# Block compression of the cached keys and values: the pages become the moving operand, copied into columns first

**Trace summary.** How to read it: one execution, slowest core, us unless ns; L and a number is a source line. 1 busy time by engine, 2 the same in 40 slices (tenths; PEclk the granted TensorE clock), 3 DMA queues, 4 the chain that set the end, 5 groups by cost and what they waited for, 6 DMA issues and landing times.

```text
span 1816.8 us, 43051 instructions
## 1 busy us (share of the span) xinstructions
PE 1649.1 (91%) x19124; PEld 1210.1 (67%) x19124; DVE 383.6 (21%) x842; ACT 264.3 (15%) x606; POOL 137.5 (8%) x198
## 2 busy tenths in 40 slices
PE   7869999799999899999888699879997999999982
PEld 5668998577777688666557455469554569845541
DVE  2999002200000200556532110000000000000002
ACT  2001002100000011454530210100010100001011
POOL 0272000030000000203300100000000000000001
PEclk9989999899999999899998799999998999999997
DMA  7965555595457361659966399998999998989995
GB/s 226 239 173 162 188 188 209 154 382 182 132 219 269 125 132 63 263 186 296 332 153 243 143 357 395 390 391 319 356 342 402 382 398 318 338 307 361 395 390 197
DMA packets 274188, 485.94 MB, mean 267 GB/s; under 512 B 32880, under 2 KB 149498, under 8 KB 273368
## 3 DMA queue, kind: packets, MB, share of 16 engines
q1 hardware_dynamic: 244096, 396.72, 63.2%
q0 software_dynamic: 13120, 45.15, 7.1%
q10 hardware_dynamic: 16792, 41.35, 6.6%
HBM read 450.52 MB, written 40.98 MB: 271 GB/s over the span
## 4 chain that ended last, share of the span: by engine, by line
PE 47%; issue 44%; DMA 3%; ACT 3%; DVE 2%; ACTq 1%; another core or an unknown queue 1%; POOL 0%; POOLq 0%; DVEq 0%
PE ps L1549 15%; PE ps L1605 9%; PE ps L1699 5%; PE ps L1721 2%; DMA arena<-in_conv_w_pw 2%; PE ps L1886 2%; PE ps L1744 2%; PE ps L1805 1%; PE ps L1897 1%; PE ps L1953 1%; PE ps L1518 1%; PE ps L1801 1%; ACT arena L951 1%; PE ps L1836 1%
## 5 line engine op out<-in xcount | busy, mean ns | idle before, releaser
L1549 PE MATMUL ps<-arena 128*128 128x288 f32 x1216 | 303.0, 413 | 6.4 <-DMA arena<-in_conv_w_pw 4.6
L1549 PEld LDWEIGHTS ps<-arena 128*128 128x128 f32 x1216 | 234.8, 194 | 73.3 <-DMA arena<-in_conv_w_pw 5.1
L2099 PE MATMUL ps<-arena 128*32 128x256 f32 x4224 | 247.9, 387 | 20.5 <-DMA arena<-in_moe_w_up 19.4
L2099 PEld LDWEIGHTS ps<-arena 128*32 128x32 f32 x4224 | 136.0, 111 | 113.3 <-issue 30.2
L1605 PE MATMUL ps<-arena 64*64 64x128 f32 x4096 | 159.5, 312 | 19.0 <-DMA arena<-in_cmp_w 13.0
L1605 PEld LDWEIGHTS ps<-arena 64*64 64x64 f32 x4096 | 155.4, 248 | 22.9 <-DMA arena<-in_cmp_w 13.4
L2046 PE MATMUL ps<-arena 128*128 128x128 f32 x1408 | 159.3, 276 | 6.5 <-DMA arena<-in_moe_w_gate 6.5
L2046 PEld LDWEIGHTS ps<-arena 128*128 128x128 f32 x1408 | 159.0, 193 | 7.4 <-issue 7.4
L2133 PE MATMUL ps<-arena 128*32 128x256 f32 x2640 | 149.3, 380 | 13.5 <-DMA arena<-in_moe_w_down 13.5
L1466 DVE TENSOR_TENSOR arena<-arena,ps 64x256 f32<-64x256 f32 (+2 forms) x66 | 32.5, 492 | 499.5 <-ACT arena L1024 499.5
L2133 PEld LDWEIGHTS ps<-arena 128*32 128x32 f32 x2640 | 82.7, 109 | 75.7 <-DMA arena<-in_moe_w_down 20.0
(11 more groups left out here) (347 smaller groups left out, 1347.1 us busy)
## 6 DMA issues: line engine op xcount, KB each, us to landing
arena<-in_moe_w_gate SPq DMA_DIRECT2D x88, 1024.0 KB, 13.6
arena<-in_moe_w_up SPq DMA_DIRECT2D x88, 1024.0 KB, 12.3
arena<-in_moe_w_down SPq DMA_DIRECT2D x88, 1024.0 KB, 12.1
arena<-in_cache_kv SPq DMA_DIRECT2D x176, 256.0 KB, 5.5
arena<-in_cache_kv POOLq DMA_DIRECT2D x80, 256.0 KB, 7.3
xg_scratch<-arena POOLq DMA_DIRECT2D x26, 512.0 KB, 18.4
arena<-in_conv_w_pw SPq DMA_DIRECT2D x12, 1024.0 KB, 12.0
arena<-in_ffn_w_gate SPq DMA_DIRECT2D x11, 1024.0 KB, 12.1
```

The lines of the kernel that those rows point to most:

```text
L1549: ins = mm(dst, w[:, k, c * P:(c + 1) * P], rhs[:, k, :], start=(k == 0), stop=(k == KD - 1))
L2099: ins = mm(ps[quarter(j), bk, 0:2 * P], XeT[:, k, quarter(g)], pair[m][k], start=(k == 0), stop=(k == KD - 1), skip_group_check=True)
```

**Old kernel.**

- time, median of 3 (lowest, highest): 1816.61 us (1816.03, 1818.58)
- profiled execution: its time, its span: 1818.53 us, 1816.8 us
- TensorE busy: 1649.1 us, 91% of the span
- ScalarE busy: 264.3 us, 15%
- mean DMA rate over the span: 267 GB/s
- matmuls of the compression (L1605): 4096 instructions, busy 159.5 us, from 109.3 to 302.9 us

**Computes.**

```python
def compress(rows, pos_emb, w1, w2):
    B, L, KVH, dh = rows.shape
    nc = L // BLOCK
    blk = rows.reshape(B, nc, BLOCK, KVH, dh) + pos_emb[None, None, :, None, :]
    flat = jnp.transpose(blk, (0, 1, 3, 2, 4)).reshape(B, nc, KVH, BLOCK * dh)
    return jax.nn.silu(flat @ w1) @ w2
...
past = cache_kv[page_table].reshape(bs, past_len, PAGED_SLOTS, N_KV_HEADS, HEAD_DIM)
kc = compress(full[:, :nc * BLOCK, 0], cmp_pos[0], cmp_w1[0], cmp_w2[0])
vc = compress(full[:, :nc * BLOCK, 1], cmp_pos[1], cmp_w1[1], cmp_w2[1])
```

**Change tried.** Two sequences and one kind (keys or values) make a group: eight groups, first the four of keys, then the four of values. SyncE issues all pages, as 128 KB copies of one kind, eight to a half buffer, and each table entry is read for keys and again for values; a copy into a half buffer waits until ScalarE has emptied it. ScalarE copies each half buffer into contiguous columns (`sets`); the weights `w1c` are stationary and the columns move. The position term enters as one more column, so its matmuls and the transposes of the hidden sums go. The weights of keys are read before the compression, those of values over them during group 3.

```diff
-        def cmp_page(eng, name, dst, n, pg):
-
-            src = a["cache_kv"][bass.ds(pg, 1), :, 0:2].rearrange("g l s k d -> (g l) s (k d)")
-            eng.dma_start(dst[:, :, n, :], src).then_inc(sem(name), 16)
+        def cmp_page(eng, h, n, pg):
+
+            src = a["cache_kv"][bass.ds(pg, 1), :, GROUPS[h // 4][0]].rearrange("g l k d -> (g l) (k d)")
+            dst = staged[:, h % 4, n].rearrange("p k d -> p (k d)")
+            eng.dma_start(dst, src).then_inc(sem(f"staged{h % 4}"), 16)
...
-            weights(2, 8)
+            weights(2, RING)
+            for q in range(4):
+                first_weight(sp, 0, 1, q)
+            weights(RING, 7)
+            sp.wait_ge(sem("pt_in"), 16)
             sp.wait_ge(sem("vec_mm"), 1)
             sp.wait_ge(sem("prefix_mm"), KD)
-            for kvi in range(2):
-                sp.dma_start(w1d[64:, kvi], a["cmp_w1"][kvi].rearrange("(l d) h -> l d h", d=HD)).then_inc(sem("w1_in"), 16)
...
-            with sp.Fori(1, NB // 2, 1) as j:
-                for h, (name, dst) in enumerate([("cmp_inA", pageA), ("cmp_inB", pageB)]):
-                    pages = [page(j * (2 * NPG) + (h * NPG + n)) for n in range(NPG)]
-                    sp.wait_ge(sem("cmp_used"), j * 2 + (h - 1))
-                    for n, pg in enumerate(pages):
-                        cmp_page(sp, name, dst, n, pg)
-
-            sp.wait_ge(sem("cmp_used"), NB - 1)
+            for h in range(4 * NG):
+                b = GROUPS[h // 4][1] + h % 4 // 2
+                pages = [page(b * NPG + h % 2 * 8 + n) for n in range(8)]
+                if h >= 4:
+                    sp.wait_ge(sem("turned_in"), h - 3)
+                for n, pg in enumerate(pages):
+                    cmp_page(sp, h, n, pg)
+                if h == 3:
+                    weights(7, 8)
+
+            sp.wait_ge(sem("cmp_used"), NG - 1)
...
-            pages = [page(n) for n in range(NPG)]
-            for n, pg in enumerate(pages):
-                cmp_page(gp, "cmp_in0", pageA, n, pg)
...
+            def turn_half(h):
+
+                i, j = divmod(h, 4)
+                act.wait_ge(sem(f"staged{h % 4}"), (i + 1) * 8 * 16)
+                sc.activation(sets[i % 2][:, :, 32 * j:32 * j + 32], staged[:, h % 4].rearrange("p n k d -> p d (n k)"), ACT.Copy)\
+                  .then_inc(sem("turned_in"), 1)
...
+            for i in range(6):
+                hidden_act(i)
...
+                    turn_in(i + 2)
+                blocks_out(i)
...
-                        for kvi in range(2):
-                            ins = mm(ps[64 * kvi:64 * kvi + 64, 2 * (b % 2) + r, 0:P], x[rows, kvi, :, d],
-                                     w1d[rows, kvi, d, :], start=(d == 0), stop=(d == HD - 1), skip_group_check=True)
+                        n = COLS + (1 if r == 0 and i % 4 == 0 else 0)
+                        for half in range(2):
+                            out_rows = slice(64 * half, 64 * half + 64)
+                            ins = mm(ps[out_rows, bk + r, 0:n], w1c[rows, d, out_rows], sets[i % 2][rows, d, 0:n],
+                                     start=(d == 0), stop=(d == HD - 1), skip_group_check=True)
...
             hidden(0, 0, HD)
...
+            for i in range(1, 7):
+                hidden(i, 0, 32)
+                project(i - 1)
+                hidden(i, 32, 40)
...
+                hidden(i, 40, HD)
+            hidden(7, 0, 12)
+            project(6)
+            hidden(7, 12, 20)
...
+            hidden(7, 20, HD)
```

More of the change, by code:

```diff
@@ L191, in build @@
         phase()
[L192 to L205, removed]
+        w1c = take(HD, P)
+        w2 = take(2, HD)
+        chid = take(16)
+        FREE = cursor[0]
         xnat = take(3, D)
@@ L208, in build @@
         vrow = take(3, P)
[L209 to L213, removed]
+        cursor[0] = FREE
+        staged = take(4, 8, NKV, HD)
+        chd = take(2, 2, NKV, NBLK)
+        tprod = take(KD, TSN)
+        posn = take(2, HD, parts=64)
+        COLS, PITCH = 2 * NPG * NKV, 132
+        SETA = cursor[0]
+        sets = [take(HD, PITCH), view(0, HD, PITCH)]
+        assert FREE + 3 * D + 2 * D + 3 * P <= FREE + 4 * 8 * KVC and HD * PITCH <= RING * SLOT
+        GROUPS = [(kvi, b) for kvi in range(2) for b in range(0, NB, 2)]
+        NG = len(GROUPS)
+        pw2w = view(SETA, 4, KD, 256)
+        phase()
+        w1 = take(2, 32, P)
+        CB = FREE
+        cursor[0] = CB
         convo = take(3, D)
@@ L217, in build @@
         top_l0 = cursor[0]
-        assert top_l0 <= CB + 16448
+        assert top_l0 <= CB + 16448 and CB + 3 * D + 4 * T + KD * 240 <= SETA
         CC = ARENA // 4 - 3400
@@ L369, in build @@
         assert top_l0 + D <= C1
-        sizes = dict(l0=top_l0, cmp=top_cmp, pa=top_pa, moe=top_moe)
+        sizes = dict(l0=top_l0, pa=top_pa, moe=top_moe)
         assert max(sizes.values()) * 4 <= ARENA, (sizes, ARENA // 4)
@@ L482, in build, with first_weight @@
         PIECES = [(0, 512), (512, 1024), (1024, 1536), (1536, PAST + TSN), (PAST + TSN, PAST + TSN + WIN + TSN)]
-        def cmp_page(eng, name, dst, n, pg):
-            src = a["cache_kv"][bass.ds(pg, 1), :, 0:2].rearrange("g l s k d -> (g l) s (k d)")
-            eng.dma_start(dst[:, :, n, :], src).then_inc(sem(name), 16)
+        def cmp_page(eng, h, n, pg):
+            src = a["cache_kv"][bass.ds(pg, 1), :, GROUPS[h // 4][0]].rearrange("g l k d -> (g l) (k d)")
+            dst = staged[:, h % 4, n].rearrange("p k d -> p (k d)")
+            eng.dma_start(dst, src).then_inc(sem(f"staged{h % 4}"), 16)
+        def first_weight(eng, kvi, r, q):
+            src = a["cmp_w1"][kvi].rearrange("(l d) h -> l d h", d=HD)[:, 16 * q:16 * q + 16, :]
+            eng.dma_start(w1c[64 * r:64 * r + 64, 16 * q:16 * q + 16, :], src).then_inc(sem(f"w1_in{q}"), 16)
         def kv_unit(eng, page, pr, u):
@@ L578, in _ @@
                   .then_inc(sem("pw2_in"), 16)
-            sp.wait_ge(sem("cmp_used"), NB)
+            sp.wait_ge(sem("cmp_used"), NG)
             weights(8, START["wout"])
@@ L648, in page @@
                                      min_val=0, max_val=NPHYS - 1)
-            gp.wait_ge(sem("pt_in"), 16)
-            gp.wait_ge(slot_used, START["pw1"] + 2)
-            pages = [page(n) for n in range(NPG)]
-            for n, pg in enumerate(pages):
-                cmp_page(gp, "cmp_in0", pageA, n, pg)
             gp.wait_ge(sem("pw1_ev"), 4)
@@ L671, in _ @@
                 nc.gpsimd.tensor_tensor(accS, accS, prod, ALU.add).then_inc(sem("tail_acc"), 1)
-            gp.wait_ge(sem("cmp_used"), NB)
+            gp.wait_ge(sem("cmp_used"), NG)
             nc.gpsimd.tensor_copy(tail.rearrange("p c (b r) -> p c b r", b=NB), fullS[:, :, :, TS:])\
@@ L727, in _ @@
                 sc.activation(acc[:, c, :], hT[:, c, :], ACT.Square).then_inc(sem("norm_sq"), 1)
+            for q in range(4):
+                first_weight(act, 0, 0, q)
+            for kvi in range(2):
+                act.dma_start(w2[:, kvi, :], a["cmp_w2"][kvi]).then_inc(sem("w2_in"), 16)
+            for kvi in range(2):
+                act.dma_start(posn[:, kvi], a["cmp_pos"][kvi]).then_inc(sem("w2_in"), 16)
             norm(0, 7)
@@ L733, in _, with turn_in @@
                   .then_inc(sem("prefix_ev"), 1)
+            def turn_half(h):
[3 more added lines that the diff above has]
+                  .then_inc(sem("turned_in"), 1)
+            def turn_in(i):
+                if i % 4 == 0:
+                    act.wait_ge(sem("w2_in"), 4 * 16)
+                    sc.activation(sets[0][0:64, :, COLS], posn[:, i // 4], ACT.Copy)
+                for j in range(4):
+                    turn_half(4 * i + j)
             for u in range(4):
@@ L740, in _ @@
                 ins.then_inc(sem("gate_act"), 1)
-                if u == 0:
-                    act.wait_ge(sem("vec_mm"), 1)
-                    for kvi in range(2):
[L744 to L759, removed]
-                ins.then_inc(sem("ch_ready"), 1)
@@ L762, in blocks_out @@
[L762 to L785, removed]
+                if u == 1:
+                    turn_in(0)
@@ new lines, in hidden_act @@
+            def hidden_act(i):
+                kvi, b0 = GROUPS[i]
+                act.wait_ge(sem("cmp_used"), i + 1)
+                bk = 2 * (i % 2)
+                if i % 4 == 0:
+                    sc.activation(pbias[:, kvi:kvi + 1], ps[:, bk, COLS:COLS + 1], ACT.Copy).then_inc(sem("pb_ready"), 1)
+                    act.wait_ge(sem("pb_ready"), kvi + 1)
+                for r in range(2):
+                    h = ps[:, bk + r, 0:COLS].rearrange("p (s n k) -> p s k n", s=2, k=NKV)
+                    dst = chd[:, i % 2].rearrange("p s k (n r) -> p s k n r", r=2)[:, :, :, :, r]
+                    ins = sc.activation(dst, h, ACT.Silu, bias=pbias[:, kvi:kvi + 1])
+                ins.then_inc(sem("ch_ready"), 1)
@@ new lines, in blocks_out @@
+            def blocks_out(i):
+                kvi, b0 = GROUPS[i]
```

(134 more changed lines are left out.)

**Predicted.** SyncE's serial page work was to bound the compression: 269 us from 43 to 312 us, then landing 3, copy 2, matmuls 20, layer norm and projection 5, so pw2 near 342 us, 39 us later, taken as 35: 1852 us, range 1830 to 1868.

**After the run.** The kernel now needs 4.0% more time.

| | before | after |
|---|---|---|
| time, median (lowest, highest) | 1817.09 us (1816.03, 1818.58) | 1889.38 us (1886.77, 1891.62) |
| ratio to before, 95% interval | | 1.0397 [1.0379, 1.0415] |
| span of the profiled execution | 1816.8 us | 1889.9 us |
| first compression matmul, start of pw2 | 109.35, 303.22 us | 104.1, 375.56 us |
| granted TensorE clock in that stretch (share of full) | 0.99 | 0.76 |

The kernel is 72.3 us slower, and the second projection (pw2) starts 375.56 - 303.22 = 72.3 us later: the whole loss arises before pw2.

A forecast was written before the change was run, and what follows sets the result against it.

The forecast's parts named there:

- SyncE's serial page work, not TensorE, will bound the stage, and the time rises: Compression: SyncE's doubled, serial page work takes 269 us, TensorE idles some 12 us in each group of 33; slower 0.84.
- A page costs about 1.05 us, 269 us in all: SyncE, compression: table load 0.55 us plus issue with register moves and gaps about 0.5 us, for 256 pages.
- Pages cannot begin before about 43 us: Start of SyncE's page work: it must wait until the prefix transposes end near 43 us.
- Landing and the last copy 5 us, the last group with layer norm and projection 25 us: After the last page issue: landing 3 us, ScalarE's copy 2, group 7's matmuls 20, layer norm and projection 5.
- Thirty-nine us, cut to 35 because some issues may be cheaper: Total loss: pw2 near 342 us, 39 us after 303, taken as 35 us since some page issues may be cheaper.
- No more than a small gain in the matmuls' pace, same tile and width: TensorE, compression: as many matmuls of the same tile and moving width, so at most a small gain in pace.
- ScalarE's copies hide: Compression: ScalarE's copies hide in TensorE's idle time, some 12 us in each group of 33.
- The other side: pages cost under 0.65 us, and the kernel takes 1782 us: Compression: loads and issues overlap or are cheap, TensorE stays the bound, stage ends near 268 us; faster 0.12.
- If nothing else bound it, the first compression matmul would start near 93 us: Compression start: a shorter wait before the first matmul starts the stage near 93 us, ending it some 35 us earlier.

**Why the prediction was wrong in size and right in direction.**

Main cause: the change makes SyncE the bound of the compression. Every page is now issued twice, as keys and as values, and its table entry is read twice; SyncE does this serially in 1.17 us a page, 299 us for 256 page copies, and waits for no other engine meanwhile, where the 4096 matmul instructions of the hidden layer need about 115 us (at 28 ns). With the table reads, and the register work that goes with them, taken out of the changed kernel it took 1777.3 us instead of 1889.4 us; with the doubled page work alone put into the old kernel that one took 1911.4 us, in a single run, instead of 1818.7 us.

- *SyncE's serial page work, not TensorE, will bound the stage, and the time rises.* Right. TensorE waited 124.4 us for ScalarE's copies (17.8 us in each of seven groups, where 12 us was predicted) and ScalarE 146.5 us for pages, while the DMA engines' share was 0.46. The Trainium skill, "Perfetto Trace Analysis", section "What 'DMA-bound' means", names the issuing engine's sequencer as a bound of its own beside the DMA engines. The two runs just named agree, and here about half of that sequencer's time (0.55 of 1.17 us a page) goes into reading the table.
- *A page costs about 1.05 us, 269 us in all.* This is the step that failed: a page cost 1.17 us, 298.6 us in all. Its parts were nearly right: the trace after shows 0.55 us for a load and 0.52 us for an undisturbed issue, together 1.07 us. The load was hit by some luck: sixteen loads that begin over 8.8 us leave fifteen gaps of 0.59 us, not sixteen of 0.55 us. The estimate took every issue as undisturbed, though the longest of before was already 4.7 us; here nineteen issues of 0.9 us and more add 18 us, and with smaller gaps a page comes to 1.17 us, 30 us more in all.
- *Pages cannot begin before about 43 us.* They began at 48.5 us, 5.5 us later. SyncE was still busy with its earlier issues: one for the first compression weights held it 11.9 us and one for the projection weights 10.8 us. In the kernel before, too, its first table load came only at 53.3 us.
- *Landing and the last copy 5 us, the last group with layer norm and projection 25 us.* Measured 7.0 us (3.31 + 3.66) and 21.5 us. The copy was put at 2 us, a figure that no row of before shows, and took 3.7 us; the matmuls were faster than assumed.
- *Thirty-nine us, cut to 35 because some issues may be cheaper.* The cut was not borne out: undisturbed issues came every 0.52 us, where 0.5 us had been assumed. The terms add up: 342 + 5.5 + 30 + 2 - 3.5 = 376 us for the start of pw2, where 375.6 us was measured, and the cut is the 4 us that are left between the forecast and the measured time.
- *No more than a small gain in the matmuls' pace, same tile and width.* Wrong, but off the path. An instruction of the compression took 27.8 ns instead of 37.6 ns: the last 44 features ran in 9.77 us. In the old kernel, contiguous stationary columns alone gave 28.4 ns instead of 38.0 ns an instruction, and 1806.1 us instead of 1818.7 us. In the changed kernel all of that gain (about 40 us over 4096 instructions) went into waits for pages. The Trainium skill, "SBUF — State Buffer", section "Door 1: The DMA port swizzle", states that an access which moves to a new 16-byte line pays a penalty. The traces of the old kernel agree for TensorE's weight loads: their median was 250 ns with columns 256 bytes apart and 133 ns with contiguous ones; no run tried other strides, so the 16 bytes themselves are not shown.
- *ScalarE's copies hide.* Right. With most copies cut to half their length the kernel took 1887.7 us, 1.7 us less, and ScalarE waited 39 us longer for pages.
- *The other side: pages cost under 0.65 us, and the kernel takes 1782 us.* Its condition did not hold: a page cost 1.17 us. The 1777.3 us that the kernel took without the table reads come near that figure by luck: there a page still cost 0.70 us, TensorE was not the only bound, and its instructions ran at the faster pace that the branch had not foreseen.
- *If nothing else bound it, the first compression matmul would start near 93 us.* It started at 104.1 us: the last matmuls of pw1 waited 11.0 us for weights that SyncE issued at 86.8 us, behind the first pages. This lies off the path, since TensorE waited for pages afterwards.

TensorE's clock is a small part. The granted clock over the stage was 0.76 against 0.99 before, a mean over stretches at 1.2 GHz (granted clock 0.50 from 165 to 170 us, after 20.2 us of waiting) and at 2.4 GHz (1.00 from 134 to 138 us). Only the last group's start lies on the path: after 13.8 us of waiting its first 96 instructions took 4.69 us, at a mean granted clock of 0.59, where 96 at 27.8 ns are 2.7 us.

What stays open: how much of SyncE's work another queue could have taken, which no run tried, and what the occasional long issues wait for. The trace holds a hint on these: of the 18 page issues of 0.9 us or more after 60 us, 14 began within 0.8 us of a 16 KB packet on q8, a DMA queue that the profile lists as one for instructions; of the other 230 only 18 did. In the run with the shorter copies it was 14 of 15 and 25 of 233. That they coincide is shown, that the one causes the other is not.

**What to carry to other kernels.**

Count a queue's serial instructions as you count an engine's work: a page copy with its table load here cost 1.2 us of SyncE, hardly less at half the size, so splitting each page in two and reading the table again doubled a cost that had just fitted under the matmuls (SyncE still had 22.4 us of waiting for page buffers to spare before). When a change makes the compute of a stage faster, work out the period of every engine and queue that feeds it. The faster matmul instructions were worth 12.7 of some 38 us in the old kernel and nothing in the changed one; only with the table reads gone did that kernel start pw2 42.5 us earlier than the old one. The stride of a stationary operand deserves a look when small tiles run slower than others of their width.

**What the runs showed of the hardware.**

- Halving a dynamic page copy from 256 KB to 128 KB shortened its issue on SyncE from 373 to 333 ns only, and its median time from issue to landing from 5.3 to 2.3 us, in kernels with different traffic beside it.
- A register load from the page table, by SyncE, took 0.27 us itself and 0.55 us to the next one, with its register work.
- 64 x 64 fp32 matmul instructions with 128 moving columns ran each 37.6 to 38 ns with stationary columns 256 bytes apart and each 27.8 to 28.4 ns with contiguous ones, at a granted clock of 1.00; the median weight load took 250 and 133 ns.
- ScalarE's copy of 2048 elements a partition, with a strided source, took 3.77 us; 1024 elements took 2.0 us.
